# Gate and up of eight experts: standing tokens, moving weights in three single-pass products, one stream of pieces

**Profiler page.** The page is one execution under the profiler, slowest core; times in us unless marked ns, Lnnn a source line. Parts: engine busy times, 40 slices in busy tenths (PEclk is TensorE's granted clock), DMA queues, the critical chain, the costliest instruction groups (busy, mean ns, idle before and its releaser), DMA issues.

```text
span 2765.8 us, 36673 instructions
## 1 busy us (share of the span) xinstructions
PE 2665.1 (96%) x13787; PEld 2145.3 (78%) x13787; DVE 1165.1 (42%) x2147; ACT 766.2 (28%) x1812; POOL 1607.0 (58%) x1778
## 2 busy tenths in 40 slices
PE   7999899999999899999999899999999998999999
PEld 3536588888888799999988676788888876788887
DVE  1156623222257223222233626557165347365372
ACT  2257621001200223332322414522022226421120
POOL 2235567777777421524462353578788662688785
PEclk9999999999999999999999999999999999999999
DMA  6731033232532489989899522433332312433331
GB/s 188 180 105 31 1 94 101 88 107 88 174 97 83 124 256 278 281 264 289 255 298 274 179 61 72 123 92 99 97 102 69 100 46 101 140 92 94 100 100 42
DMA packets 449183, 371.06 MB, mean 134 GB/s; under 512 B 16926, under 2 KB 388327, under 8 KB 448362
## 3 DMA queue, kind: packets, MB, share of 16 engines
q1 hardware_dynamic: 429504, 321.62, 39.2%
q0 software_dynamic: 12240, 33.00, 3.9%
q10 hardware_dynamic: 7258, 14.03, 2.1%
HBM read 335.59 MB, written 32.41 MB: 133 GB/s over the span
## 4 chain that ended last, share of the span: by engine, by line
PE 89%; DVE 4%; issue 2%; ACT 2%; DMA 1%; POOL 1%; SPq 0%; ACTq 0%; another core or an unknown queue 0%; DVEq 0%; POOLq 0%
PE bank L654 19%; PE bank L656 19%; PE bank L655 19%; PE bank L836 15%; PE bank L848 1%; PE bank L1252 1%; PE bank L1268 1%; PE bank L1269 1%; PE bank L1270 1%; PE bank L900 1%; PE bank L931 1%; PE bank L948 1%; PE bank L914 1%; PE bank L957 1%; DMA ring<-in_moe_w_up 1%
## 5 line engine op out<-in xcount | busy, mean ns | idle before, releaser
L2195 POOL TENSOR_TENSOR unit_parts<-ring,unit_parts 128x512 fp32r<-128x512 f32 x580 | 806.7, 1391 | 48.4
L2193 POOL TENSOR_SCALAR unit_parts<-ring 128x512 fp32r<-128x512 f32 x580 | 427.1, 736 | 387.6 <-PE bank L656 324.9
L654 PE MATMUL bank<-x_hi,unit_parts 128*128 128x512 f32 x1408 | 553.2, 393 | 0.8 <-issue 0.8
L656 PE MATMUL bank<-x_hi,unit_parts 128*128 128x512 f32 x1408 | 548.4, 389 | 0.0
L655 PE MATMUL bank<-x_lo,unit_parts 128*128 128x512 f32 x1408 | 548.0, 389 | 0.0
L836 PE MATMUL bank<-arena,ring 128*128 128x160 f32 x2816 | 389.5, 301 | 9.0 <-DMA ring<-in_moe_w_up 4.7
L836 PEld LDWEIGHTS bank<-arena,ring 128*128 128x128 f32 x2816 | 387.8, 192 | 10.3 <-DMA ring<-in_moe_w_up 5.0
L654 PE MATMUL bank<-unit_parts,hid_parts 128*128 128x512 f32 x784 | 307.9, 393 | 2.4 <-POOL unit_parts L2195 1.8
L654 PEld LDWEIGHTS bank<-x_hi,unit_parts 128*128 128x128 f32 x1408 | 264.5, 188 | 57.5 <-issue 2.8
L656 PEld LDWEIGHTS bank<-x_hi,unit_parts 128*128 128x128 f32 x1408 | 264.3, 188 | 55.4
L655 PEld LDWEIGHTS bank<-x_lo,unit_parts 128*128 128x128 f32 x1408 | 264.4, 188 | 54.8 <-issue 1.0
(11 more groups left out here) (398 smaller groups left out, 3592.4 us busy)
## 6 DMA issues: line engine op xcount, KB each, us to landing
ring<-in_moe_w_gate SPq DMA_DIRECT2D x88, 512.0 KB, 6.5
ring<-in_moe_w_up SPq DMA_DIRECT2D x88, 512.0 KB, 7.5
ring<-in_w_up SPq DMA_DIRECT2D x88, 512.0 KB, 5.1
ring<-in_moe_w_down SPq DMA_DIRECT2D x40, 1024.0 KB, 5.2
ring<-in_w_down SPq DMA_DIRECT2D x16, 1024.0 KB, 5.0
ring<-in_od_w_in SPq DMA_DIRECT2D x24, 512.0 KB, 4.7
ring<-in_ffn_w_gate SPq DMA_DIRECT2D x22, 512.0 KB, 4.0
ring<-in_ffn_w_up SPq DMA_DIRECT2D x22, 512.0 KB, 5.3
```

The costliest lines, as they stand in the source:

```text
L654: pe.matmul(ps, a[0], b[0], start=start, stop=False)
L656: return pe.matmul(ps, a[1], b[0], start=False, stop=stop)
L2193: pool.tensor_scalar(hi, raw, 1.0, 1.0, ALU.mult, ALU.mult).then_inc(S("units_rounded"), 1)
L2195: pool.tensor_tensor(lo, raw, hi.bitcast(F32), ALU.subtract).then_inc(S("units_split"), 1)
```

**Timings so far.**

- three runs: 2772.43, 2766.97, 2760.32 us; median 2766.97
- span of the profiled execution: 2765.8 us, 36673 instructions
- TensorE busy: 2665.1 us, 96% of the span
- VectorE, ScalarE, POOL busy: 1165.1 (42%), 766.2 (28%), 1607.0 (58%)
- chain that ended last: TensorE 89%, VectorE 4%, issue 2%, ScalarE 2%, DMA 1%, POOL 1%
- read from memory: 335.59 MB; 256 to 298 GB/s in the eight slices of the experts' stage
- the experts' stage: from about 945 to 1565 us of the span

**Task.**

```python
logits = xt @ w_router + b_router
top_logit, top_e = lax.top_k(logits, 2)
top_w = softmax(top_logit)
# for each expert e, over the tokens xb that chose it:
h = silu(xb @ w_gate[e]) * (xb @ w_up[e])     # 1024 -> 1408
y += scatter((h @ w_down[e]) * w[:, None])    # 1408 -> 1024
```

**Modification.** Gate and up are turned round: the 128 main tokens of an expert stand (as a hi and a lo part) and the weights move, as in down. The weights of an expert become one stream of 18 pieces of up to 2048 columns: for each of three blocks of hidden columns (4, 4 and 3 times 128) two pieces of gate and two of up, each four blocks of 128 input rows (rows of 2 KB, or 1.5 KB in the last block), then six pieces of down. Every piece goes the same way: loaded as one transfer, the 32 tail tokens multiplied with it raw in plain fp32 (`tail`), rounded by ScalarE (`round_piece`, three buffers), split in place by VectorE (`split_piece`), and the three products of the main tokens (`main_up`, `main_down`). The tail of piece n + 2 comes ahead of the main products of piece n. The hidden rows come out with tokens on the partitions, so TensorE turns them (`turn_hidden`) before down. The gains are multiplied onto the tokens by POOL, ahead of the gather; xnT is saved to memory, because two of the three rounding buffers take its place. Banks are given by hand, the side work is spread over pieces, and POOL's last gathers are paced by the pieces.

```diff
...
-DOWN_HI = 3
-TAILS_AHEAD, TAILS_AT_ONCE = 6, 6
-S5_PAIR = 3
+FF_BLOCKS = ((0, 4), (4, 4), (8, 3))
+UP_PIECES = 4 * len(FF_BLOCKS)
+PIECES = UP_PIECES + (KE + 1) // 2
+AHEAD_E, HI_BUFS = 2, 3
...
+            def gather_bank(e, k0):
+                return claim(("xg", e, k0), at=k0 // PER_BANK)
...
+                pe.wait_ge(S("gains_applied"), NT)
...
+            def piece_source(e, p):
+
+                if p >= UP_PIECES:
+                    k0 = 2 * (p - UP_PIECES)
+                    kn = min(2, KE - k0)
+                    return kn, D, A["moe_w_down"][0, e][k0 * P:(k0 + kn) * P, :]
+                j0, jn = FF_BLOCKS[p // 4]
+                W = A["moe_w_gate" if p % 4 < 2 else "moe_w_up"][0, e]
+                k0 = 4 * (p % 2)
+                return 4, jn * P, W[k0 * P:(k0 + 4) * P, j0 * P:(j0 + jn) * P]
+
+            def tail(n):
+
+                e, p = divmod(n, PIECES)
+                kn, w, src = piece_source(e, p)
+                slot = take_slot([(0, kn, w, src)], False)
+                raw = ring[:, slot * SLOT:slot * SLOT + kn * w]
+                piece = dict(raw=raw, lo=ring_lo[:, slot * SLOT:slot * SLOT + kn * w], w=w, kn=kn, entry=chunks[-1],
+                             arrived=(slot_landed[slot], landed[slot]), raw_read=None, used=None)
+                pieces.append(piece)
+                pe.wait_ge(*piece["arrived"])
+                b, last = p // 4, p % 4 == 3
+                if p < UP_PIECES:
+                    jn, up = FF_BLOCKS[b][1], p % 4 // 2
+                    if p % 4 == 0:
+                        if b == 0:
+                            for k0 in range(0, KD, PER_BANK):
+                                wait_drained(pe, ("xg", e, k0))
+                        claim(("et", e, b), at=5 if b == 1 else 2)
+                    ps = bank(("et", e, b))
+                    for k in range(kn):
+                        kk = 4 * (p % 2) + k
+                        for q in range(jn):
+                            ins = pe.matmul(ps[32 * q:32 * q + 32, up * P:(up + 1) * P], xe_tail[:, kk, :],
+                                            raw[:, k * w + q * P:k * w + (q + 1) * P], start=kk == 0, stop=kk == KD - 1)
+                    key = ("et", e, b)
+                else:
+                    last = p == PIECES - 1
...
+                    for k in range(kn):
+                        kk = 2 * (p - UP_PIECES) + k
+                        if kk in (0, 4, 8):
+                            wait_drained(pe, ("hTt", e, kk // 4))
+                        for q in range(4):
+                            ins = pe.matmul(ps[32 * q:32 * q + 32, 0:256], hidE_tail[:, kk, :],
+                                            raw[:, k * D + 256 * q:k * D + 256 * q + 256], start=kk == 0, stop=kk == KE - 1)
+                    key = ("y", e, 2)
+                if last:
+                    fill(ins, key)
+                    piece["raw_read"] = filled_sem(key)
...
+            def main_up(n):
+
+                e, p = divmod(n, PIECES)
+                piece, b, up = pieces[n], p // 4, p % 4 // 2
+                hi, lo, w = piece_hi[n % HI_BUFS], piece["lo"], piece["w"]
+                key = ("eu" if up else "eg", e, b)
+                if p % 2 == 0:
+                    claim(key, at=(3 if b == 1 else 0) + up)
+                ps = bank(key)
+                pe.wait_ge(S("piece_split"), n + 1)
+                for k in range(4):
+                    kk = 4 * (p % 2) + k
+                    ins = matmul3(ps[:, 0:w], (xe_hi[:, kk, :], xe_lo[:, kk, :]),
+                                  (hi[:, k * w:(k + 1) * w], lo[:, k * w:(k + 1) * w]), kk == 0, kk == KD - 1)
+                if p % 2:
+                    fill(ins, key)
+                    used_by = filled_sem(key)
+                else:
+                    used[0] += 1
+                    ins.then_inc(S("rows_used"), 1)
+                    used_by = (S("rows_used"), used[0])
+                piece["used"] = piece["entry"][2] = used_by
+
+            def main_down(n):
+
+                e, p = divmod(n, PIECES)
...
+                pe.wait_ge(S("piece_split"), n + 1)
+                for k in range(piece["kn"]):
+                    kk = 2 * (p - UP_PIECES) + k
+                    if kk in (0, 4, 8):
+                        wait_drained(pe, ("hT", e, kk // 4))
+                    for m in range(2):
+                        cols = slice(k * D + m * 512, k * D + (m + 1) * 512)
+                        ins = matmul3(bank(("y", e, m))[:, :], (hidE_hi[:, kk, :], hidE_lo[:, kk, :]),
+                                      (hi[:, cols], lo[:, cols]), kk == 0, kk == KE - 1)
...
+            def turn_hidden(e, b):
+
+                jn = FF_BLOCKS[b][1]
+                wait_drained(pe, ("eu", e, b))
+                wait_drained(pe, ("et", e, b))
+                ps = claim(("hTt", e, b), at=7)
+                fill(pe.transpose(ps[:, 0:32 * jn], hE_tail[0:32 * jn, :], c("ident")[0:32 * jn, 0:32 * jn]), ("hTt", e, b))
+                ps = claim(("hT", e, b), at=6)
+                for q in range(jn):
+                    ins = pe.transpose(ps[:, q * P:(q + 1) * P], hE[:, q * P:(q + 1) * P], c("ident"))
+                fill(ins, ("hT", e, b))
...
+                if e < S5_ROUNDS and p in (2, 3):
+                    turn_s5(e, p - 2)
+                elif e == S5_ROUNDS and p == 2:
...
-            for e in range(NE):
-                wait_drained(pe, ("xg", e, 2 * PER_BANK))
-                up_pairs(f"moe{e}", KE, A["moe_w_gate"][0, e], A["moe_w_up"][0, e], xg, CAP,
-                         lambda j, e=e: turn_runs(e - 1) if e and j == S5_PAIR else None)
-                down(e, (lambda e=e: gather(e + 1)) if e + 1 < NE else None)
+            for n in range(AHEAD_E):
+                tail(n)
+            for n in range(NE * PIECES):
+                e, p = divmod(n, PIECES)
+                if n + AHEAD_E < NE * PIECES:
+                    tail(n + AHEAD_E)
+                if e:
+                    turn_runs(e - 1, p)
+                if p in (5, 9, 13):
+                    turn_hidden(e, (p - 5) // 4)
+                if p == 14 and e + 1 < NE:
+                    gather(e + 1)
+                (main_up if p < UP_PIECES else main_down)(n)
...
+                    kn = min(PER_BANK, KD - k0)
+                    ps = wait_filled(act, ("xg", e, k0))[:, 0:kn * CAP].rearrange("p (k n) -> p k n", k=kn)
+                    act.activation(xe_tail[:, k0:k0 + kn, :], ps[:, :, P:CAP], ACT.Copy)
+                    act.activation(xe_hi[:, k0:k0 + kn, :], ps[:, :, 0:P], ACT.Copy).then_inc(S("expert_rounded"), 1)
...
+            def round_piece(n):
+
+                piece = pieces[n]
+                act.wait_ge(*piece["arrived"])
+                if n >= HI_BUFS:
+                    act.wait_ge(*pieces[n - HI_BUFS]["used"])
+                act.activation(piece_hi[n % HI_BUFS][:, 0:piece["kn"] * piece["w"]], piece["raw"], ACT.Copy)\
+                   .then_inc(S("piece_rounded"), 1)
...
+            def gate(e, b):
+
+                rows, w = 32 * FF_BLOCKS[b][1], FF_BLOCKS[b][1] * P
+                before = (e, b - 1) if b else (e - 1, len(FF_BLOCKS) - 1)
+                if before[0] >= 0:
+                    wait_drained(act, ("et",) + before)
+                    wait_drained(act, ("eu",) + before)
+                ps = wait_filled(act, ("et", e, b))
+                act.activation(sgE_tail[0:rows, :], ps[0:rows, 0:P], ACT.Silu)
+                ps = wait_filled(act, ("eg", e, b))
+                drain(act.activation(sgE[:, 0:w], ps[:, 0:w], ACT.Silu), ("eg", e, b))
...
+                ps = wait_filled(act, ("hT", e, b))
+                act.activation(hidE_hi[:, j0:j0 + jn, :], ps[:, 0:jn * P].rearrange("p (q n) -> p q n", q=jn), ACT.Copy)\
+                   .then_inc(S("expert_rounded"), 1)
...
+            act.wait_ge(S("xn_saved"), 16)
+            for n in range(AHEAD_E):
+                round_piece(n)
             gather(0)
...
+            for n in range(NE * PIECES):
+                e, p = divmod(n, PIECES)
+                if p == 13:
+                    round_hid(e, 2)
+                if n + AHEAD_E < NE * PIECES:
+                    round_piece(n + AHEAD_E)
+                if p == 0 and e:
+                    store_y(e - 1)
+                if e:
+                    turn_runs(e - 1, p)
+                if p in (2, 6, 10):
+                    gate(e, (p - 2) // 4)
+                if p in (5, 9):
+                    round_hid(e, (p - 5) // 4)
+                if p == 4 and e == 0:
+                    load_first_rows()
+                if p == 14 and e + 1 < NE:
                     gather(e + 1)
-                for k in range(6 if e + 1 < NE else 3, KE):
-                    round_down(e, k)
-                store_y(e)
+            store_y(NE - 1)
...
+            pool.wait_ge(S("router_bias_in"), 32)
+            for t in range(NT):
+                wait_filled(pool, ("nt", "od_ffn", t, 1))
```

(45 more changed lines are left out.)

230 lines of the change are left out of this document (85 added, 145 removed).

**Forecast.** The sum of TensorE's instructions was taken to bound the experts' stretch. Added to 2767 us, the terms -2 - 4.7 - 3 + 2 + 2.5 + 10 = +4.8 gave 2772 us, range 2741 to 2806.

**Effect.** Run time went up by 0.58%.

| | before | after |
|---|---|---|
| median of 20 runs each | 2769.7 us | 2785.4 us |
| span of the profiled execution | 2765.8 us | 2784.7 us |
| VectorE, ScalarE, POOL busy | 1165, 766, 1607 us | 1367, 910, 1712 us |

The ratio of the two is 1.0058, 95% interval 1.0046 to 1.0069: slower by 0.6%, a little more than one can tell from no change. It lies inside the stated range (2741 to 2806), but on the wrong side of the bound between "same" and "slower" (2781).

The account below looks back on a forecast made before the run.

Parts of the forecast that it names:

- The likeliest case: Whole kernel: 2772 us, no change that can be measured, own range 2755 to 2786; chance 0.47.
- the period: Experts' stretch: an expert without side work takes 69 to 72 us; below 68.5 or above 73 would be wrong.
- the short block: Products of the 32 tail tokens on TensorE: each block costs 1.1 to 1.25 us.
- TensorE per expert: TensorE's instructions per expert: 30.6 + 14.0 + 1.5 + 1.8 - 48.1 = -0.2 us, -2 us for eight (-26 to +15).
- POOL late in expert 3: Expert 3's side transposes: POOL's work stretches by 1.7, TensorE waits 7 us plus 2.7; +10 us (0 to +20).
- the rival that takes the port as fully locked: VectorE and POOL's shared port: stretch 2.3, longer wait in expert 3, VectorE loses too; +27, 2799 us; chance 0.23.
- The loads: Weight loads in the experts: 2 us for loads behind side transfers (0 to 12), -4.7 in the last expert.
- loads late: Weight loads: two in flight, each of 144 pieces 0.2 us late, 29 us, 2801 us; chance 0.08.
- The last expert's gathers: Last expert: eight gathers go out one per piece, removing the 4.7 us load wait; -4.7 us (0 to -4.7).
- The end of the stage: End of the experts' stage: as before; eight additions move into the last eight pieces, covered by the norm there; no cost.
- The start: Start of the experts' stage: 2 MB copy of xnT takes 12 us, first product at 962 to 963; +2.5 us (0 to +10).
- The splits: VectorE's splits: the 5.0 us of waits, mostly in down, find 4 us of slack; -3 us (-5 to 0).

Follow-up runs that it names:

- the run with twice the changes: The changed kernel with each block of short products cut in two around the first three wide products of the piece; span 2814.6 us, one execution.
- One piece ahead: The changed kernel with short products, rounding and split one piece ahead in place of two; 2778.9 us, ratio 1.0021 to the kernel before.
- with the gathers paced: The changed kernel one piece ahead, gathers 1.5 pieces apart, expert 3's side transposes later, additions earlier, skip in four steps; 2753.0 us, ratio 0.9943 to the kernel before.
- the covers without it: The changed kernel two pieces ahead, with gathers 1.5 pieces apart, expert 3's side transposes later, additions earlier, skip in four steps; 2764.9 us, ratio 0.9985 to the kernel before.

**Why the prediction was right and wrong.**

The likeliest case was no measurable change, 2772 us; it is 2785, slower by 0.6%. The range held it, the sign of the sum was right, and the sum was a third of what was measured. That it lies in the range is in part luck: the loads, the splits and the end of the stage cost 26 us more than I took for them, and the stream, the start, the first expert and POOL gave back 15, all by terms that I had mis-sized or left out. Of the signs that I named, the period (69.7), the short block (1.2) and POOL's wait in expert 3 came true; the waits for loads, a sign of being wrong, came too, at the short products. Step by step:

- **TensorE per expert, right and a little high.** Forecast -0.2 us, measured -0.9. The wide products run at the dense layer's 0.2265, which I had kept as the bound, not at 0.231. The short blocks cost 1.2 us with their changes of shape, as said (1.1 was taken for 24 instructions, it is 1.2). The mechanism, that the interleaving eats what the fewer passes save, was right: 18 blocks at 0.35 us for start and change are 6.3 us per expert, an estimate from the run with twice the changes.
- **POOL late in expert 3, right.** Forecast 7 us of wait and 2.7 of slow products; measured 5.3 and 2.8. The list and what follows to the stores took 36.0 us (1122.74 to 1158.73) for 20.6 bare, a stretch of 1.75 where I had 1.7; the rival that takes the port as fully locked, 2.3, falls. That the number fits so well is luck: VectorE was busy for 26.0 of the 36.0 us, 72% and not 57%, and each of its us cost POOL 15.4 / 26.0 = 0.59, not 0.72. The Trainium skill, SBUF — State Buffer, in the section on its two sides, has the lock last for a whole instruction; the trace agrees for the single instruction (POOL's addition ended behind the split), and POOL's instructions in the gaps between the splits make the mean.
- **The loads, wrong.** The step "I take 2 us in all for loads caught behind side transfers (0 to 12)", with "-4.7" for the last expert, gave -2.7; it was +10.9. I compared two iterations, 7.8 us, with a load's median of 5.2, and left out that two are in flight while POOL stores 1.5 MB beside them. The wait at 1173.4 shows it: POOL issued its six stores from 1158.73 on and SP the load at 1163.01, which so had not landed 10 us later; the transfers ran at 0.97 of the engines meanwhile (SP's and POOL's timelines, and the transfer engines' share and GB/s at the end of the row of 1160 to 1170 us):

```profile
1163.01 5.95 SPq L1623 DMA_DIRECT2D ring<-in_moe_w_gate  x2
...
1158.73 4.56 POOL L2515 DMA_DIRECT2D s_stream<-arena  x6 [0.29 <-POOL arena L2508]
```

```profile
1160.00:1170.00 10.00, 10.00 (x70) 7.11 (x69) 7.24 (x8) 7.00 (x11) 4.31 (x8) 1.00 0.97 330
```

The rival "loads late" had the mechanism with every piece a little late; in fact a few pieces were late by much, those of more than 2 us with half the clock behind them. One piece ahead leaves 1.8 us of it, and with the gathers paced nothing; the covers without it leave 16.0 us.
- **The last expert's gathers, wrong.** One per piece did not free the loads: 0.55 + 3.80 us of waits in place of 4.72. Nor does it in the kernel before, where the wait only moved.
- **The end of the stage, left out.** "The end is as before, but the eight additions of results move into the last eight pieces ...; the norm there covers those" was a cost at nothing whose cover fails: three additions, 3.9 us, stand ahead of the last rows. The wait itself is +1.9; the products at half clock and the norm behind it are +8.4, the largest single item but the loads, and no term of mine had it.
- **The start, wrong in sign.** I took +2.5 for the copy of 2 MB; it landed in 8.3 us, not 12, and the first short products need no split, so that TensorE starts 3.1 us earlier than before. With three blocks done ahead, the first wide product comes 24.9 us after the router's, against 24.4 for the first product of before.
- **The splits, half right.** No waits in down any more, as said, but 2.9 us in expert 5, where the skip's eight products on VectorE take 6.3 us under POOL's tables.

**What to carry to other kernels.**

When a ring's slot is given a longer life (here by a use ahead of the split and in place), count what is left for loads in flight, and compare the time left with a load's landing while the side transfers run, not with its median. A wait of a few us on TensorE cost what it lasted and about half as much again in slow products (17.6 + 8.1 us for 11.7 + 5.3 us of waits), and ahead of products with gaps in them, which did not bring the clock back here, several times that (8.4 us behind 2.7): look at what stands in front of such a stretch. When work moves to the end of a stage, read the engine's order to its last instruction.

**What the runs showed that I had not expected.**

A block of short products in three of the array's strips takes as long as one in four (24 instructions 1.00 us, 32 instructions 1.01): a strip left empty saves nothing. The closing products, 0.33 us apart at full clock, kept it for their whole 11.7 us in seven executions; in the other seven the clock fell within their first ten, and they stayed at 0.575 apart to the last: they neither lose the clock by themselves nor win it back. And doubling the changes of shape, 6 us per expert, cost 30 us in the span and not 48: 7 us of the difference are the closing products, which kept their clock in that execution, and most of the rest are loads and POOL's tables, which a slower TensorE waits for less.
